# Masked products for all keys replaced by a weighted state of the earlier key tiles in an mLSTM branch

## The diff under test

The earlier key tiles 0 to 6 no longer meet the queries one by one. Each is turned back (four 128x128 transposes on TensorE into one of three PSUM banks, `turn_kb`), VectorE multiplies it by a weight per key and head on its way back into kb (`weigh_kb`), and TensorE sums its products with the values into a state of 128x129 per head (`past_state`), which ScalarE copies to SBUF (`state_out`). The queries, multiplied by a factor of their own (`q_state`), meet that state in one product per head. The own tile alone keeps its masked product. The turning and weighing lie between the two halves of the queries; the small transposes of the gate rows move ahead of them. The running maximum at the start of the own tile (`M_start`) goes to all partitions by way of DRAM. The buffers sw and wT shrink, with padding so that other places stay.

```diff
+TURN_BANKS = (6, 7, 5)
...
+            def turn_kb(t):
+
+                bank = TURN_BANKS[t % 3]
+                if t == 0:
+                    pe.wait_ge(kb_set, ML_HEADS)
+                    pe.wait_ge(evac, 15)
+                elif t == 1:
+                    pe.wait_ge(evac, 16)
+                elif t == 2:
+                    pe.wait_ge(gate_out, 2)
+                else:
+                    pe.wait_ge(kb_set, ML_HEADS + t - 2)
+                for h in range(ML_HEADS):
+                    last = pe.transpose(PS[:, bank, h * P:(h + 1) * P], kb[:, h, PAST + t * P:PAST + (t + 1) * P], ident[:])
+                last.then_inc(kb_mm, 1)
...
                 if half == 0:
+                    pe.wait_ge(gate_v, 5)
+                    pe.wait_ge(evac, 14)
+                    ml_rows = slice(ROW_FB, ROW_FB + ML_HEADS)
+                    for t in range(TT):
+                        pe.transpose(PS[:, 5, t * ML_HEADS:(t + 1) * ML_HEADS], rows_u[ml_rows, t * P:(t + 1) * P],
+                                     ident[ml_rows, ml_rows])
+                    pe.wait_ge(gate_a, 5)
+                    pe.transpose(PS[:, 5, TT * ML_HEADS:(TT + 1) * ML_HEADS], em[ml_rows, :],
+                                 ident[ml_rows, ml_rows]).then_inc(gate_turn, 1)
                     pe.wait_ge(own_set, 3)
-                    pe.wait_ge(evac, 13)
+                else:
+                    turn_kb(2)
+                    turn_kb(3)
...
                     last.then_inc(whole_used, 1)
-
-
-            pe.wait_ge(gate_v, 5)
-            pe.wait_ge(evac, 16)
-            ml_rows = slice(ROW_FB, ROW_FB + ML_HEADS)
-            for t in range(TT):
-                pe.transpose(PS[:, 5, t * ML_HEADS:(t + 1) * ML_HEADS], rows_u[ml_rows, t * P:(t + 1) * P],
-                             ident[ml_rows, ml_rows])
-            pe.wait_ge(gate_a, 5)
-            pe.transpose(PS[:, 5, TT * ML_HEADS:(TT + 1) * ML_HEADS], em[ml_rows, :],
-                         ident[ml_rows, ml_rows]).then_inc(gate_turn, 1)
+                    if s == 1:
+                        turn_kb(0)
+                        turn_kb(1)
+                    elif s == 2:
+                        turn_kb(4)
+                        turn_kb(5)
+            turn_kb(6)
 
             def vb_free(b):
                 if b == 0:
                     pe.wait_ge(qa_out, 1)
                 elif b < 5:
                     pe.wait_ge(qb_step, 1)
-                elif b == 5:
-                    pe.wait_ge(gate_out, 2)
+                else:
+                    turned = next(t for t in range(OWN - 1, -1, -1) if TURN_BANKS[t % 3] == b)
+                    pe.wait_ge(kb_set, ML_HEADS + turned + 1)
...
-            def keys_queries(h):
-                b = 2 * (h % 2)
-                if h == 0:
-                    pe.wait_ge(probT_even, FOX_PAIRS)
-                    pe.wait_ge(qb_step, 3 + 4 * TAPS)
-                    pe.wait_ge(conv_done, ML_HEADS)
-                elif h == 1:
-                    pe.wait_ge(probT_odd, FOX_PAIRS)
-                else:
-                    pe.wait_ge(sw_set, h - 1)
-                for t in range(TT):
-                    last = pe.matmul(PS[:, b + t // 4, (t % 4) * P:(t % 4 + 1) * P],
-                                     kb[:, h, PAST + t * P:PAST + (t + 1) * P], qbT[:, h, :], start=True, stop=True)
-                last.then_inc(kq_mm, 1)
-
-            def numerators(h):
-
-                cols = slice((h % 2) * (ML_DIM + 1), (h % 2 + 1) * (ML_DIM + 1))
-                pe.wait_ge(sw_set, h + 1)
-                if h == 0:
+            def own_keys_queries():
+
+                pe.wait_ge(probT_even, FOX_PAIRS)
+                pe.wait_ge(qb_step, 3 + 4 * TAPS)
+                for h in range(ML_HEADS):
+                    last = pe.matmul(PS[:, 0, h * P:(h + 1) * P], kb[:, h, PAST + OWN * P:PAST + SEQ], qbT[:, h, :],
+                                     start=True, stop=True)
+                last.then_inc(kb_mm, 1)
+
+            def two_heads_cols(h):
+                return slice((h % 2) * (ML_DIM + 1), (h % 2 + 1) * (ML_DIM + 1))
+
+            def past_state(pair):
+
+                if pair == 0:
+                    pe.wait_ge(kb_set, ML_HEADS + OWN)
                     pe.wait_ge(prob_set, FOX_HEADS)
                     pe.wait_ge(edges_set, 2)
-                elif h == 2:
+                else:
                     pe.wait_ge(inv_rows_set, 1)
-                for t in range(TT):
-                    last = pe.matmul(PS[:, 4 + h // 2, cols], sw[:, h % 2, t, :], vb[:, t, h, :], start=t == 0,
-                                     stop=t == TT - 1)
-                last.then_inc(num_mm, 1)
+                for h in range(2 * pair, 2 * pair + 2):
+                    for t in range(OWN):
+                        last = pe.matmul(PS[:, 4 + pair, two_heads_cols(h)], kb[:, h, PAST + t * P:PAST + (t + 1) * P],
+                                         vb[:, t, h, :], start=t == 0, stop=t == OWN - 1)
+                last.then_inc(kb_mm, 1)
+
+            def numerators(pair):
+
+                pe.wait_ge(num_in, 2)
+                pe.wait_ge(w_set, 3 + pair)
+                for h in range(2 * pair, 2 * pair + 2):
+                    dst = PS[:, 4 + pair, two_heads_cols(h)]
+                    pe.matmul(dst, sw[:, h, :], vb[:, OWN, h, :], start=True, stop=False)
+                    pe.matmul(dst, q_state[:, h, :], state[:, h, :], start=False, stop=True).then_inc(num_mm, 1)
...
             turn_inverse()
-            keys_queries(0)
+            own_keys_queries()
+            past_state(0)
             values(FOX_PAIRS - 1)
             fill(1 + 2 * FOX_PAIRS)
-            keys_queries(1)
+            past_state(1)
             fill_gb(gb)
             numerators(0)
-            keys_queries(2)
             fill_gb(gb + 1)
             numerators(1)
-            keys_queries(3)
-            numerators(2)
-            fill_gb(gb + 2)
-            numerators(3)
-            for n in range(gb + 3, gb + 7):
+            for n in range(gb + 2, gb + 7):
                 fill_gb(n)
             fill_gb(gb + 7)
...
+            act.wait_ge(M_stored, 32)
+            act.dma_start(M_start[:], M_start_row.partition_broadcast(P)).then_inc(M_in, 16)
...
+            act.wait_ge(w_arg, 1)
+            act.activation(w_past[:], w_past[:], ACT.Exp).then_inc(w_set, 1)
+            split_hi(FIRST["vb"] + 1)
...
-            def weights(h):
-
-                act.wait_ge(w_arg, 2 * (h + 1))
-                act.activation(wT[:, h % 2], wT[:, h % 2], ACT.Exp).then_inc(w_set, 1)
+            def state_out(pair):
+
+                act.wait_ge(kb_mm, OWN + 2 + pair)
+                act.activation(state[:, 2 * pair:2 * pair + 2, :].rearrange("p h n -> p (h n)"),
+                               PS[:, 4 + pair, 0:2 * (ML_DIM + 1)], ACT.Copy).then_inc(w_set, 1)
...
-                if j in (1, 2):
-                    weights(j - 1)
+                if j == 1:
+                    act.wait_ge(w_arg, 4)
+                    act.activation(w_own[:], w_own[:], ACT.Exp).then_inc(w_set, 1)
                 split_hi(FILL_NEXT[3 + 2 * j])
-            for n in FILL_NEXT[10:]:
-                split_hi(n)
+            split_hi(FILL_NEXT[10])
+            state_out(0)
...
+            dve.wait_ge(gate_turn, 1)
+            dve.wait_ge(M_in, 16)
+            gate_cols = PS[:, 5, 0:TT * ML_HEADS].rearrange("p (t h) -> p t h", h=ML_HEADS)
+            dve.tensor_tensor(w_past[:], gate_cols[:, 0:OWN, :],
+                              M_start[:].unsqueeze(1).to_broadcast([P, OWN, ML_HEADS]), ALU.subtract).then_inc(w_arg, 1)
+            dve.tensor_copy(u_col[:], gate_cols).then_inc(gate_out, 1)
+            dve.tensor_copy(em_col[:], PS[:, 5, TT * ML_HEADS:(TT + 1) * ML_HEADS]).then_inc(gate_out, 1)
+
+            def weigh_kb(t):
+
+                if t == 0:
+                    dve.wait_ge(w_set, 1)
+                dve.wait_ge(kb_mm, t + 1)
+                dve.tensor_tensor(kb[:, :, PAST + t * P:PAST + (t + 1) * P],
+                                  PS[:, TURN_BANKS[t % 3], :].rearrange("p (h n) -> p h n", h=ML_HEADS),
+                                  w_past[:, t, :].unsqueeze(2).to_broadcast([P, ML_HEADS, P]), ALU.mult).then_inc(kb_set, 1)
+
+            for t in range(4):
+                weigh_kb(t)
...
+            weigh_kb(4)
+            weigh_kb(5)
...
+            weigh_kb(6)
...
-            def weight_args(j):
-
-                if j == 0:
-                    dve.wait_ge(M_in, 16 * ML_HEADS)
-                if j >= 2:
-                    dve.wait_ge(sw_set, j - 1)
-                dve.tensor_tensor(wT[:, j % 2], u_col[:, :, j].unsqueeze(2).to_broadcast([P, TT, P]),
-                                  M_bc[:, j, :].unsqueeze(1).to_broadcast([P, TT, P]), ALU.subtract).then_inc(w_arg, 1)
-                dve.wait_ge(w_arg, 2 * j + 1)
```

(110 more changed lines are left out.)

## The program it belongs to

```python
# b: running sum of log f within the chunk; li: log input gate; m: running maximum; (C, n): state of the chunks before
m_t = jnp.maximum(b + m, jnp.max(D, axis=-1))               # D = b_t - b_s + li_s, causal
w_inter, w_intra = jnp.exp(b + m - m_t), jnp.exp(D - m_t[..., None])
s = jnp.einsum('bhtd,bhsd->bhts', qi, ki) * w_intra
num = w_inter[..., None] * jnp.einsum('bhvk,bhtk->bhtv', C, qi) + jnp.einsum('bhts,bhsv->bhtv', s, vi)
den = w_inter * jnp.einsum('bhk,bhtk->bht', n, qi) + jnp.sum(s, axis=-1)
h = num / jnp.maximum(jnp.abs(den), jnp.exp(-m_t))[..., None]
```

## Where the time went without the edit

| measure | value |
|---|---|
| time, median of 3 runs | 397.02 us (396.61 to 416.91) |
| the profiled execution: its own time | 395.48 us |
| the profiled execution: span of the slowest core | 393.7 us (cores 393.1 to 393.7) |
| granted TensorE clock, mean of each core | 0.999 to 1.000 |
| TensorE matmuls busy | 388.1 us, 99% of the span |
| VectorE busy | 261.5 us, 66% |
| ScalarE busy | 215.1 us, 55% |
| GpSimd busy | 56.4 us, 14% |
| chain of work that ended last, by engine | TensorE 92%, ScalarE 3%, VectorE 2%, DMA 2%, issue 1% |
| HBM read | 77.12 MB, 197 GB/s over the span |

### Profiler output for the unedited kernel

One profiled execution on the slowest core, in us unless ns is written; L12 is line 12 of the kernel. 1 busy time (PEld: TensorE's weight loads), 2 busy tenths in 40 slices (PEclk: granted clock), 3 DMA queues, 4 the chain that ended last, 5 costly groups with the idle time before them and its releaser, 6 DMA issues.

```text
span 393.7 us, 5149 instructions; the slowest of 8 cores (393.1 to 393.7 us)
## 1 busy us (share of the span) xinstructions
PE 388.1 (99%) x2037; PEld 316.7 (80%) x2037; DVE 261.5 (66%) x306; ACT 215.1 (55%) x265; POOL 56.4 (14%) x53
## 2 busy tenths in 40 slices
PE   7999999999999999999999999999999999999997
PEld 6788868888888888888887788897567888888895
DVE  2660032646998224659259976878777999999982
ACT  3656742620132442241577675447739998787850
POOL 1042450020603202656010000100000000000000
PEclk9999999999999999999999999999999999999999
DMA  6999743231111125620525769898599999999931
GB/s 158 322 340 322 227 81 120 98 107 55 54 53 55 53 55 171 181 103 0 160 108 191 237 223 310 260 337 272 173 292 317 322 328 347 327 331 317 347 121 53
DMA packets 24440, 78.06 MB, mean 198 GB/s; under 512 B 4024, under 2 KB 5276, under 8 KB 24416
## 3 DMA queue, kind: packets, MB, share of 16 engines
q1 hardware_dynamic: 22984, 76.31, 58.8%
q10 hardware_dynamic: 1032, 0.86, 1.6%
q0 software_dynamic: 400, 0.55, 0.8%
HBM read 77.12 MB, written 0.53 MB: 197 GB/s over the span
## 4 chain that ended last, share of the span: by engine, by line
PE 92%; ACT 3%; DVE 2%; DMA 2%; issue 1%; SPq 0%; ACTq 0%
PE PS L490 7%; PE PS L491 7%; PE PS L492 7%; PE PS L936 5%; PE PS L934 5%; PE PS L935 5%; PE PS L503 4%; PE PS L504 4%; PE PS L505 4%; PE PS L558 4%; PE PS L802 3%; PE PS L559 3%; PE PS L566 3%; PE PS L791 3%; PE PS L793 3%; PE PS L792 3%
## 5 line engine op out<-in xcount | busy, mean ns | idle before, releaser
L1011 ACT ACTIVATE W_hi<-W_raw 128x1024 fp32r<-128x1024 f32 x113 | 116.0, 1056 | 65.2 <-PE PS L492 17.8
L471 DVE TENSOR_TENSOR W_lo<-W_raw,W_hi 128x1024 fp32r<-128x1024 f32 x104 | 123.2, 1227 | 37.7 <-ACT W_hi L1011 37.4
L490 PE MATMUL PS<-W_hi,actT_hi 128*128 128x512 f32 x128 | 49.9, 390 | 0.0
L491 PE MATMUL PS<-W_lo,actT_hi 128*128 128x512 f32 x128 | 49.8, 389 | 0.0
L492 PE MATMUL PS<-W_hi,actT_lo 128*128 128x512 f32 x128 | 49.8, 389 | 0.0
L471 POOL TENSOR_TENSOR W_lo<-W_raw,W_hi 128x1024 fp32r<-128x1024 f32 x9 | 23.1, 2570 | 100.0 <-ACT W_hi L1011 99.9
L934 PE MATMUL PS<-W_hi,h_hi 128*128 128x512 f32 (+1 forms) x96 | 36.6, 382 | 0.0
L936 PE MATMUL PS<-W_hi,h_lo 128*128 128x512 f32 (+1 forms) x96 | 35.7, 372 | 0.0
L935 PE MATMUL PS<-W_lo,h_hi 128*128 128x512 f32 (+1 forms) x96 | 35.7, 371 | 0.0
L492 PEld LDWEIGHTS PS<-W_hi,actT_lo 128*128 128x128 f32 x128 | 24.0, 188 | 5.0
L490 PEld LDWEIGHTS PS<-W_hi,actT_hi 128*128 128x128 f32 x128 | 24.0, 188 | 5.0
(11 more groups left out here) (244 smaller groups left out, 684.1 us busy)
## 6 DMA issues: line engine op xcount, KB each, us to landing
W_raw<-w_slots SPq DMA_DIRECT2D x125, 512.0 KB, 9.0
xT<-x_by_dim SPq DMA_DIRECT2D x6, 512.0 KB, 12.4
X_first<-x SPq DMA_DIRECT2D x5, 512.0 KB, 19.0
X_more<-x SPq DMA_DIRECT2D x3, 512.0 KB, 19.8
xT<-x_by_dim SPq DMA_DIRECT2D x3, 256.0 KB, 7.1
W_raw<-w_slots SPq DMA_DIRECT2D x2, 256.0 KB, 5.1
rstd_bc<-rstd_row ACTq DMA_DIRECT2D x1, 512.0 KB, 5.2
x_own<-x SPq DMA_DIRECT2D x1, 512.0 KB, 8.6
```

The costliest lines, as they stand in the source:

```text
L471: return engine.tensor_tensor(lo, raw(n), hi.bitcast(F32), ALU.subtract)
L490: pe.matmul(PS[:, t, :], actT_hi[:, k, tok], hi[:, cols], start=k == 0, stop=False)
L491: pe.matmul(PS[:, t, :], actT_hi[:, k, tok], lo[:, cols], start=False, stop=False)
L1011: act.activation(parts(n)[0], raw(n), ACT.Copy).then_inc(hi_set, 1)
```

## A guess before measuring

TensorE was taken to bound the kernel from 125 to 290 us: 15.7 us of work removed, 13.2 us added, a gain of 2.5 us, and up to 0.5 us returned elsewhere. Predicted 394.6 us, range 393.3 to 397.4 us.

## Timing with the edit

Slower: a run takes 1.2% more time than it did.

The changed kernel took 401.79 us (median of 4 runs) and the kernel before 396.81 us (4 runs). The ratio is 1.0117, with a 95% interval of 1.0082 to 1.0152, so it is 1.2% slower. The forecast was 394.6 us.

A forecast was written before the change was run, and what follows sets the result against it.

The forecast's parts named there:

- what counts is TensorE's own work: From 125 to 290 us: TensorE waits only 0.7 us, so its removed and added work decides, a gain of 2.5 us.
- The sum of removed and added work: On TensorE: 15.7 us of products removed; 3.3 us of transposes, 1.0 and 8.9 us of products added, 13.2 us.
- that takes load off: Attention and gb slots: VectorE loses four passes, ScalarE most exponentials; TensorE waits there only 0.2 us, so up to 0.5 us returns.
- The way to the other side: At the turned keys: a late weight slot holds back VectorE's first weighing; TensorE waits 4 to 5 us, time 399 us.

## Review

### Why the prediction was wrong

The forecast was 394.6 us, 2.5 us of gain on TensorE; the changed kernel took 401.79 us for 396.81 us.

**The main cause: products that the change doesn't touch became slower, as the activations moved by 32 bytes in SBUF.** The change puts a tile of 16 bytes per partition, `M_start`, ahead of the activations and shortens the padding there by the sizes that the tiles have in the source. The tile is given 32 bytes, and another 16 go unused behind `w_past`, so the activations and all tiles behind them stand 32 bytes higher (163360 for 163328), while the weight slots, which stand lower, stay. The rounded float32 products of 512 columns that take an activation and a weight slot then start every 233.3 ns instead of every 226.7 ns, at a granted clock of 1.00 in both kernels, in the first pass as in the last network. From the kernel before to the changed one, the stages with such products grew by 2.1 us up to the pass of the fox keys, 1.3 us in it, 1.2 us in the pass of the mLSTM values and 2.0 us in the SwiGLU network, 6.6 us in all on the profiled executions. With the paddings alone corrected, so that the tiles stand on their old places, the changed kernel took 396.14 us, 0.9975 of the kernel before (0.9959 to 0.9991), instead of 1.0117; by these times the place cost 5.6 us. The kernel before, with 32 bytes of padding more and nothing else, took 403.93 us, 1.0181 of itself. With the weight slots moved by 32 bytes as well, it took 397.04 us, 1.0009, so the distance between the two counts.

**The step that failed first: "what counts is TensorE's own work", summed over the products that the change removes (15.7 us) and adds (13.2 us).** The sum silently took the pace of all other products as given. On a kernel whose TensorE is busy 99% of 393.7 us, 3% in the pace of most products (6.7 of 226.7 ns) is more than the 2.5 us of that sum. The diff showed the move: a tile of four elements, and padding shortened by just its elements, where the built program gives it 32 bytes. That other places stay was taken from the padding and not worked out.

**The sum of removed and added work was right in its large part.** It had 15.7 us of products removed in the mLSTM, 9.9 us of products added there and 3.3 us of transposes added beside the own queries. With the tiles on the old places, the mLSTM and the gb slots take 25.3 us for 29.5 us, 4.1 us less with a new wait of 1.7 us in them; without the wait that is the forecast 15.7 - 9.9 = 5.8 us. The own queries take 16.5 us for 13.9 us, 2.6 us more, where the transposes were put at 3.3 us.

**The step that failed second: "that takes load off", VectorE's and ScalarE's passes saved in the mLSTM, with up to 0.5 us returned and no new wait.** In place of a return TensorE has a new wait of 1.7 us for the low part of the last gb slot, and the fox attention is 0.3 us longer. VectorE could not use what it was spared: in the mLSTM it idled 10.0 us for 6.1 us before, most of it until ScalarE's next high part, for which ScalarE waited until TensorE had used a slot. Then it has its statistics and low parts in one stretch, in which TensorE, with less work of its own, catches up with it. Between the second gb slot and the last one TensorE had 32 products of the mLSTM to do, 7.0 us on core 1, and now has four, 0.8 us. When VectorE made the wanted low part ahead of the statistics, on the old places, the wait moved to the next slot (1.9 us), and the kernel took 0.9992 of the kernel before (0.9971 to 1.0014), no better than the 0.9975 without that edit. (In its profiled execution the granted clock fell to 0.50 for 3.4 us behind that wait on five of the eight cores, and these took 0.8 us longer in the output projections than the other three; but on the other three nothing was won either.) Whether places for more weight slots, or another order of VectorE's whole stretch, would remove the wait was not tried. So of the forecast 2.5 us 1.0 us is there once the places are right: 5.8 us less in the mLSTM, less 2.6, 1.7 and 0.3 us is 1.2 us by stages.

**The way to the other side that the prediction named, a late weight slot that holds back the first weighing of the turned keys and costs 4 to 5 us (399 us),** didn't happen. The turning and weighing run without a wait of TensorE, and the own queries grew by less than was forecast. That these 399 us lie nearer to the result than 394.6 us is luck: the loss had another cause.

What stays open: why the distance matters. The distance between the weight slots and the activations was fast at its old value, also with both moved, and at 256 bytes less; it was slow at 32 and 64 bytes more. Whether it is one operand of a product against the other, or the next load of weights against the running product, was not told apart, nor was any other distance tried. That at 64 bytes more one pass, with the roles of the operands exchanged, ran at 229 ns is not explained either. The 0.3 us more in the fox attention were not followed up.

### What to carry to other kernels

After any edit of the tiles, compare the byte addresses of the built program with those of the tuned one, not the sizes in the source: a tile of 16 bytes took 32 here, and the shift cost 5.6 us where the change itself was worth 1.0 us. If groups that a change doesn't touch differ in their starts (0.70 us for 0.68 us per three products), and from the first pass on, look for a moved operand before any wait, and restore the old places alone as the first experiment. Work taken from the busiest engine counts only as far as the others keep up where it was taken. Look at what they wait for ahead of their next stretch without a break: if it is the busiest engine itself, as for VectorE here, sparing them work there gives them nothing to use.

### What the runs showed of the hardware

Float32 products in rounded parts, 128x128 by 512 columns with a load of weights for each, ran at 226.7 or 233.3 ns in all passes looked at but one, by the distance of the tiles alone, at a granted clock of 1.00. `actT_hi` at byte 163360 was slow beside weight slots at 33280 (403.93 us) and fast beside weight slots at 33312 (397.04 us). At 163392 it was slow beside 33280 (401.66 us; the pass with the activations as the operand of 512 columns took 229 ns there), and at 163072 fast (ratio 0.9986). Products of 128 to 131 columns kept their means of 272 to 276 ns in the changed kernel.

The Trainium skill, in "SBUF — State Buffer", section "Operand start alignment", states that an fp32 operand must start at a multiple of its four bytes, and that this is about legality, not speed. All places here keep that rule. In speed they differ here by 6.7 ns a product.

The Trainium skill, in "TensorE: Matmul & The Clock Gate", section "Wait — 56ns, not 53.3ns?", puts the start-to-start of back-to-back products on a warm array at the columns over 2.4 GHz and about 2.5 ns, an estimate of 215.8 ns for 512 columns. The passes here have 226.7 ns at best, for products that each follow a load of weights, at a granted clock of 1.00. The measurement decides.
